# Where attention's exponentials are divided by their sum: diagonal matrices and products with ones, or a scale in place on GpSimd

### What does this kernel compute?

```python
def forget_attend(q, q_idx, k, v, fk, fq):
    s = jnp.einsum('bqhd,bkhd->bhqk', q, k, preferred_element_type=jnp.float32) * (HEAD_DIM ** -0.5)
    s = s + (jnp.transpose(fq, (0, 2, 1))[..., :, None] - jnp.transpose(fk, (0, 2, 1))[..., None, :])
    mask = jnp.arange(k.shape[1])[None, :] <= q_idx[:, None]
    s = jnp.where(mask, s, NEG)
    p = jax.nn.softmax(s, axis=-1)
    return jnp.einsum('bhqk,bkhd->bqhd', p.astype(v.dtype), v)
...
            o = prompt_attend(q, k_all, v_all, F_all)     # blocks of 128 query rows, by forget_attend
...
        o = o.reshape(bsz, n, W_B).astype(h.dtype)
        out = (o * jax.nn.silu(zg)) @ b_out_w[j]
```

### What does the change do?

GpSimd multiplies the exponentials of a block and head by their reciprocal sum in place in `Sb`, all their columns, and TensorE's transposes wait for that (`s_norm`) and no longer for the exponentials (`s_exp`). The tiles `diag` and `ones` and TensorE's `norms` are gone, and the gate is one product and not two. VectorE takes the LONG reciprocals one head at a time, in steps k = 2 and k = 3, ahead of that step's logits; before, it took both at the end of k = 3.

```diff
-                def reciprocals(R, u):
-
-                    pool.wait_ge(s_rinv, 2 * R + u + 1)
-                    if R >= 2 and u == LONG:
-                        pool.wait_ge(s_norm, R - 1)
-                    for h in range(2):
-                        pool.tensor_scalar(diag[:, R % 2, u, h, :], ident[:, :], rinv[:, R % 2, u, h:h + 1], None,
-                                           ALU.mult).then_inc(s_diag, 1)
+                def scale(R, u, h):
+
+                    pool.wait_ge(s_rinv, 3 * R + (h + 1 if u == LONG else 3))
+                    t = Sb[:, R % 2, h, row(R, u)]
+                    pool.tensor_scalar(t, t, rinv[:, R % 2, u, h:h + 1], None, ALU.mult).then_inc(s_norm, 1)
...
-                reciprocals(0, LONG)
+                for h in range(2):
+                    scale(0, LONG, h)
                 for R in range(RN):
-                    reciprocals(R, SHORT)
+                    for h in range(2):
+                        scale(R, SHORT, h)
                     if R + 1 < RN:
                         mask(R + 1, SHORT)
-                        reciprocals(R + 1, LONG)
+                        for h in range(2):
+                            scale(R + 1, LONG, h)
                     if R + 2 < RN:
                         mask(R + 2, LONG)
...
                 def turn_probs(R, c, h):
                     i, b0, w, at = chunk(R, c)
-                    pe.wait_ge(s_exp, 4 * R + 2 * (c // 2) + h + 1)
+                    pe.wait_ge(s_norm, 4 * R + 2 * (c // 2) + h + 1)
...
-                def norms(R):
-
-                    pe.wait_ge(s_diag, 4 * R + 4)
-                    if R == 0:
-                        pe.wait_ge(s_ones, 2)
-                    for u in (LONG, SHORT):
-                        for q in range(P // QUAD):
-                            at = 2 * P + (P if u == LONG else 0)
-                            mm = pe.matmul(ps[q * QUAD:(q + 1) * QUAD, 5, at:at + P], ones[:, 0:QUAD],
-                                           diag[:, R % 2, u, q * QUAD // HD, :], start=True, stop=True)
-                    mm.then_inc(s_norm, 1)
...
-                    if now and k == 3:
-                        norms(R)
...
-                def invert(R, u):
-                    dve.wait_ge(s_exp, 4 * R + 2 * u + 2)
-                    dve.reciprocal(rinv[:, R % 2, u, :], rsum[:, R % 2, u, :]).then_inc(s_rinv, 1)
+                def invert(R, u, lo, hi):
+                    dve.wait_ge(s_exp, 4 * R + 2 * u + hi)
+                    dve.reciprocal(rinv[:, R % 2, u, lo:hi], rsum[:, R % 2, u, lo:hi]).then_inc(s_rinv, 1)
...
                 def gate(R):
...
-                    dve.wait_ge(s_norm, R + 1)
...
-                    o, inv = (ps[:, 5, x * P:(x + 2) * P].rearrange("p (i n) -> p i n", n=P) for x in (0, 2))
-                    link(dve, dve.tensor_tensor(z, inv, z, ALU.mult))
+                    o = ps[:, 5, 0:2 * P].rearrange("p (i n) -> p i n", n=P)
                     dve.tensor_tensor(og, o, z, ALU.mult).then_inc(s_gate, 1)
...
                     if 0 <= R < RN and k == 0:
-                        invert(R, SHORT)
+                        invert(R, SHORT, 0, 2)
+                    if 0 <= R + 1 < RN and k >= 2:
+                        invert(R + 1, LONG, k - 2, k - 1)
...
-                    if 0 <= R + 1 < RN and k == 3:
-                        invert(R + 1, LONG)
```

More of the change, by code:

```diff
@@ L1540, in stage_attention @@
         Sb = a.take("Sb", [P, 2, 2, NBLK * P])
-        diag = a.take("diag", [P, 2, 2, 2, P])
+        a.at = between_at + 5 * D * 4
         z_s = a.take("z_s", [P, NP, NS])
@@ L1545, in stage_attention @@
         PTn = a.take("PTn", [NS, HG * QUAD])
-        ones = a.take("ones64", [P, HD])
         assert a.at <= actL_at, a.at - actL_at
@@ L1669, in stage_attention @@
         s_S, s_bias, s_mask, s_max, s_exp = (sem(n) for n in ("s_S", "s_bias", "s_mask", "s_max", "s_exp"))
-        s_rinv, s_diag, s_norm = sem("s_rinv"), sem("s_diag"), sem("s_norm")
+        s_rinv, s_norm = sem("s_rinv"), sem("s_norm")
         s_PT, s_PTe, s_O, s_gate = (sem(n) for n in ("s_PT", "s_PTe", "s_O", "s_gate"))
@@ L1828, in _ @@
                 pool.memset(B[:, 1, :], 0.0).then_inc(s_ones, 1)
-                pool.memset(ones[:, :], 1.0).then_inc(s_ones, 1)
                 plink(pool, pool.memset(mpre[:, :, :], 1.0))
@@ L2328, in _ @@
                 dve.wait_ge(s_PT, 6 * RN)
-                dve.wait_ge(s_norm, RN)
                 dve.wait_ge(s_bias, 6 * RN)
```

### What did one profiled run look like?

How to read it: one execution, slowest core, us unless ns; L and a number is a source line. 1 busy time by engine, 2 the same in 40 slices (tenths; PEclk the granted TensorE clock), 3 DMA queues, 4 the chain that set the end, 5 groups by cost and what they waited for, 6 DMA issues and landing times. The chain is left out here.

```text
span 1860.8 us, 34444 instructions
## 1 busy us (share of the span) xinstructions
PE 1760.6 (95%) x13824; PEld 1467.3 (79%) x13824; DVE 834.3 (45%) x1210; ACT 510.1 (27%) x985; POOL 625.1 (34%) x526
## 2 busy tenths in 40 slices
PE   5999999999998999979999999979999999999898
PEld 2899999999996776769999999946666666665585
DVE  2721613505445567552101001046776677666453
ACT  3310110101121222211000001026555555555411
POOL 2423223224248878522222223232221112212530
PEclk8999999999999999989999999999999999999999
DMA  9223323342156544325433345259999999997742
GB/s 343 92 80 118 95 96 95 96 146 74 45 201 221 192 139 145 120 61 134 120 87 84 92 152 160 109 188 325 328 328 318 336 327 323 332 333 260 251 128 74
DMA packets 202169, 332.66 MB, mean 179 GB/s; under 512 B 34977, under 2 KB 135994, under 8 KB 199651
## 3 DMA queue, kind: packets, MB, share of 16 engines
q1 hardware_dynamic: 172147, 288.24, 47.1%
q10 hardware_dynamic: 29864, 42.22, 6.4%
HBM read 285.95 MB, written 44.45 MB: 178 GB/s over the span
## 5 line engine op out<-in xcount | busy, mean ns | idle before, releaser
L86 POOL CAST w_hi_a<-w_raw_a 128x1024 fp32r<-128x1024 f32 (+1 forms) x129 | 136.7, 1060 | 676.1 <-PE ps L100 553.9
L100 PE MATMUL ps<-actH,w_hi_a 128*128 128x352 f32 x1656 | 362.4, 327 | 0.0
L100 PE MATMUL ps<-actH,w_lo_a 128*128 128x352 f32 x1656 | 357.3, 323 | 0.0
L100 PE MATMUL ps<-actL,w_hi_a 128*128 128x352 f32 x1656 | 356.8, 324 | 0.0
L88 POOL TENSOR_TENSOR w_lo_a<-w_raw_a,w_hi_a 128x1024 fp32r<-128x1024 f32 (+1 forms) x129 | 315.0, 2442 | 10.3
L100 PEld LDWEIGHTS ps<-actH,w_hi_a 128*128 128x128 f32 x1656 | 280.1, 189 | 13.6 <-issue 13.4
L100 PEld LDWEIGHTS ps<-actH,w_lo_a 128*128 128x128 f32 x1656 | 284.6, 188 | 0.0
L100 PEld LDWEIGHTS ps<-actL,w_hi_a 128*128 128x128 f32 x1656 | 281.5, 188 | 0.0
L2282 DVE COPY KT<-ps 128x512 f32<-128x512 f32 x128 | 88.1, 690 | 182.6 <-PE ps L1966 182.2
L1858 POOL TENSOR_SCALAR diag<-ident,rinv 128x128 f32<-128x128 f32 x128 | 75.6, 602 | 240.3 <-DVE rinv L2232 240.3
L1966 PE MATMUL ps<-ident,K 128*128 128x128 f32 x992 | 132.7, 278 | 14.9 <-PEq L154 5.6
(11 more groups left out here) (248 smaller groups left out, 2300.9 us busy)
## 6 DMA issues: line engine op xcount, KB each, us to landing
V<-in_cache_v_dram SPq DMA_DIRECT2D x128, 512.0 KB, 5.2
K<-in_cache_k_dram SPq DMA_DIRECT2D x124, 512.0 KB, 5.3
w_raw_a<-in_a_out_w_dram SPq DMA_DIRECT2D x48, 512.0 KB, 3.6
ada<-in_ada_w_dram SPq DMA_DIRECT2D x16, 1024.0 KB, 7.0
w_raw_a<-in_a_in_w_dram SPq DMA_DIRECT2D x32, 512.0 KB, 5.9
g_d<-g ACTq DMA_DIRECT2D x16, 528.0 KB, 2.7
mov_t<-g_d SPq DMA_DIRECT2D x16, 528.0 KB, 4.6
ada<-in_ada_w_dram SPq DMA_DIRECT2D x16, 512.0 KB, 4.9
```

The costliest lines, as they stand in the source:

```text
L86: pool.tensor_copy(high, raw).then_inc(w["hi_ready"], 1)
L100: mm = pe.matmul(acc[:, c, 0:CH], wt[:, j % SPL, k, :], act[:, k0 + k, c * CH:(c + 1) * CH], start=first and k == 0 and s == 0, stop=last ...
```

### How long did it take before?

| | before |
|---|---|
| median of 3 runs | 1862.78 us |
| lowest, highest | 1861.15, 1863.18 us |
| the profiled execution's own time | 1862.49 us |
| its span in the profile | 1860.8 us |
| TensorE matmul busy | 1760.6 us (95%) |
| VectorE, ScalarE, GpSimd busy | 834.3, 510.1, 625.1 us |
| GpSimd, diagonal tiles (L1858), 128 in all | 75.6 us, 602 ns each |

### What happened to the run time?

About level: a run takes 0.35% less time than it did.

| | before | after |
|---|---|---|
| median of 7 runs | 1863.01 us | 1856.43 us |
| lowest, highest | 1861.15, 1865.64 us | 1854.45, 1859.43 us |
| ratio | | 0.9965, 95% interval 0.9953 to 0.9976 |
| span of the profiled execution | 1860.8 us | 1853.8 us |

The change makes the kernel faster by 6.6 us, 0.35%. That is the forecast direction and less than half of the forecast 15.6 us, and the time lies within the forecast range of 1842 to 1857 us by 0.6 us.

What follows compares the result with a forecast made beforehand. The prediction took TensorE to set the pace, busy 49.3 of 50 us. Products removed gave 17.6 us, less 2 us for late pages, so 15.6 us faster: 1847 us, range 1842 to 1857, with 0.85 chance of faster.

Steps and rivals of the forecast that it cites:

- The size of the products: On TensorE ahead of the next transposes: products with ones hold 0.55 us a round, 17.6 us over 32 rounds, all saved.
- Nothing new lies on the path: On GpSimd: scales take 6.7 us a round, with masks 7.5 of 15.8 us, fit beside TensorE and cost nothing.
- The DMA engines: In page loading: at 0.95 share they need 15.0 us a round, so late pages take back 2 us of the gain.
- The strongest way to slower: Long block's second head: at 4.7 ns a column, row maximum 1.4 us late, 27 us lost, 1890 us; slower given 0.08.

### Why the prediction missed

The change took eight products with ones a round off TensorE and had GpSimd scale the exponentials in place. The prediction said 15.6 us faster; it is 6.6 us. The main cause is that the products were worth 11.9 us and not 17.6, and that the scales, forecast to cost nothing, cost some 6: a wait at the start of the pipeline with the lower clock behind it took 4.05, and waits for the scales in the last rounds took 2.0. 11.9 - 4.05 - 2.0 = 5.9 us. The profiled executions differ by 6.4 us from the start of the rounds on; the change gained 0.55 us more up to round 26 than the kernel with the products alone left out, and why is open.

**The size of the products, forecast 0.55 us x 32 = 17.6 us: too large.** With the products alone left out the kernel took 1849.45 us against 1862.31, 12.7 us less by the ratio of the runs (10.1 to 15.1), 11.9 from the start of the rounds to the end of the span in the traces, or 0.37 a round. TensorE was the limit, as forecast; the term was read wrongly. It was the distance from the start of the products to the start of the next transposes. But the transposes also keep a distance from the 32-column group ahead of them when that is another one. In the kernel before, the weight loads of the last value products, of the products with ones and of the next page's transposes:

```profile
1407.59 0.35 PEld L1940 LDWEIGHTS ps<-PT,Vt 128*32 128x32 f32 x8
...
1407.91 0.46 PEld L1953 LDWEIGHTS ps<-diag,ones 128*32 128x32 f32 x16
...
1408.57 0.86 PEld L1966 LDWEIGHTS ps<-ident,K 128*128 128x128 f32 x8 [0.20 <-issue]
```

and after:

```profile
1408.08 0.35 PEld L1938 LDWEIGHTS ps<-PT,Vt 128*32 128x32 f32 x8
...
1408.63 0.86 PEld L1952 LDWEIGHTS ps<-ident,K 128*128 128x128 f32 x8 [0.20 <-issue]
```

From the loads of the value products to those of the transposes it was 0.98 us and is 0.55, a gain of 0.43; the idle 0.20 us ahead of the transposes stays. The Trainium skill, "TensorEngine Tiling (Array Packing)", section "Key Properties", says that a change of tiling mode drains TensorE; by that, the wait belongs to the switch and not to the products, and the 0.20 us that stay in both traces agree.

In the fourth round of each pair of heads the gain is only 0.18 us, since another engine holds the next transposes there. After the change:

```profile
1451.32 2.03 ACT L2163 ACTIVATE Sd<-Sd,dstat 128x2080 f32<-128x2080 f32 x1
...
1453.35 0.57 ACT L2127 COPY KT<-ps 128x512 f32<-128x512 f32 x1
...
1454.17 1.06 PE L1952 MATMUL ps<-ident,K 128*128 128x128 f32 x8 [0.21 <-ACT KT L2127]
```

ScalarE's 2.03 us exponential of the sample part puts off its copy of the last page, which the transposes wait for. 20 rounds at 0.44 and 6 at 0.18 make the 9.9 us that the change gained over rounds 0 to 25. With the products alone left out the six gave only 0.09 each, which is the 0.55 us above. That the exponential is the cause is read from this chain alone; no run took it away.

**"Nothing new lies on the path", so the scales cost nothing: right in the middle, wrong at both ends.** With products of the same size put back beside the scales the kernel took 1867.14 us, by the ratio 4.8 us more than before. The claim was read from one round in mid-stage, and there it held: in that kernel the distance to the kernel before stayed at 2.86 us from round 0 to round 26. After the change the mask behind the long scale ended at 1410.17, 0.27 us ahead of the row maximum, and a scale of 1024 columns took 2.85 us for a forecast 2.7. A scale costs 2.5 ns a column.

The first miss is the start. GpSimd's program had the mask of round 1 ahead of the first scale. The old order cost nothing, because only products late in round 0 read the diagonal tiles; the new one holds the first transposes, which the prediction had a step or more behind the scale. The scale waited 4.0 us for its turn, TensorE waited 2.22 us for the scale, and the granted clock was 0.66 in the 5 us around, where the kernel before had 1.00. The first transposes started 2.39 us later behind the page's, and the work behind them took 1.66 us longer, together 4.05 us. With the first scale put ahead of that mask both were gone, and the step cost 0.00 us; the kernel took 1853.1 us where the change took 1856.43. With scales of 128 columns the step cost 0.20 us. The Trainium skill, "TensorE: Matmul & The Clock Gate", section "What's actually happening", has TensorE's clock follow how busy it has been; the change, and the change with the products put back, have the wait and 0.66 there, and the kernels without it 1.00, which agrees.

The second miss is the last rounds, where no more pages are transposed, rounds are shorter, and GpSimd also splits the first weights and gated outputs for the output projection. After the change:

```profile
1741.99 2.36 POOL L1867 TENSOR_TENSOR oglo_l<-ogin_l,oghi_l 128x1024 fp32r<-128x1024 f32 x1
...
1744.33 3.11 POOL L1854 TENSOR_SCALAR Sb<-Sb,rinv 128x512 f32<-128x512 f32 x2
...
1745.95 0.66 PE L1921 MATMUL ps<-ident,Sb 128*128 128x128 f32 x4 [1.55 <-POOL Sb L1854]
```

A split of 2.36 us stands ahead of the scale, and TensorE waits 1.55 us. The waits of TensorE's matmuls for a scale between 1700 and 1760 us, after the change (us in total, times, longest):

```profile
PE ps L1921 <- POOL Sb L1854: 2.6, 3, 1.6
```

With scales of 128 columns there was no such wait, and from round 26 to the end the kernel gained 2.6 us over before, with full ones 0.6: the length costs 2.0 us. How much of it the order of splits and scales alone would give back wasn't tried.

**The DMA engines, forecast to take back 2 us: the traces show no such loss.** Their share went from 0.95 to 0.96 in the same 50 us of mid-stage (331 to 337 GB/s), and to 0.97 or 0.98 in the kernels that ran faster still. Between 1240 and 1760 us TensorE's weight loads waited for a K page four times before, 5.7 us in all, and once after, 0.9 us. This term hid part of the other misses, and without it the forecast would have been 17.6 us; that the measured time still lies inside the stated range, by 0.6 us, is luck, with the other two terms off by some 6 us each.

**The strongest way to slower**, a scale at 4.7 ns a column, needed each row maximum 1.4 us late. In the round read it started 0.06 us later than before.

### What carries over to other kernels?

Work that moves from beside a software pipeline into its chain has to be followed through the fill and the drain too: an order of an in-order engine that costs nothing in mid-stage can hold the first consumer, and here that took a third of the gain. The price of a group of TensorE's products is the distance between its neighbours with it, less the distance that they keep without it. After a change like this, set the timelines of before and after side by side by the same piece of work: a gain that grows evenly and one step that loses it are seen at once, where totals of busy time show neither.

### What did the hardware show that was not expected?

A wait of 2.22 us at the start of the stage cost 1.66 us more, because TensorE went on at 1.2 GHz: 16 products that take 1.92 us took 2.96. TensorE was busy 2.51 of the 5 us from 1260 us on, where the kernel before had 3.40 and kept the full clock.

GpSimd's scale on a scalar per partition takes 2.5 ns a column (2849 ns for 1024, 602 for 128), as much as its two-input subtraction (2605 ns for 1024) and far over its mask (407 ns for 256, 2011 ns for 1920). VectorE didn't slow when GpSimd was busy 14 us more in 50: between 1280 and 1700 us the copies of K took 690 ns before and 691 after, the row maxima 1358 and 1360 ns, the logits 615 and 609. The Trainium skill, "SBUF — State Buffer", section "Who interferes with whom", says that a VectorE instruction with at most one SBUF input, outside the two-port modes, doesn't contend with GpSimd; each of the three above reads at most one tile of columns from SBUF and the rest from PSUM, and the trace agrees.
